# A hybrid decoder layer on 8 cores: split blocks in pairs, rounded seven steps ahead, and the B blocks first

**Profiler page.** How to read it: one execution, slowest core, us unless ns; L and a number is a source line. 1 busy time by engine, 2 the same in 40 slices (tenths; PEclk the granted TensorE clock), 3 DMA queues, 4 the chain that set the end, 5 groups by cost and what they waited for, 6 DMA issues and landing times.

```text
span 1054.8 us, 13687 instructions; the slowest of 8 cores (1045.6 to 1054.8 us)
## 1 busy us (share of the span) xinstructions
PE 842.4 (80%) x5622; PEld 440.6 (42%) x5622; DVE 290.1 (28%) x593; ACT 236.7 (22%) x376; POOL 294.6 (28%) x456
## 2 busy tenths in 40 slices
PE   5699899998998999999997966766666666666664
PEld 5476666666666666656662311211111111111111
DVE  5442425354615343433334403000000000000012
ACT  3133415242523342234242000100000000000000
POOL 1245243534423524254323001222322222300000
PEclk9999899999999999999998998999999999999998
DMA  8999779998898799998999999999999999999998
GB/s 270 339 345 316 247 260 311 327 297 272 288 330 252 261 325 312 323 345 278 321 322 296 343 346 338 341 343 344 334 341 344 343 330 349 344 339 327 334 338 323
DMA packets 47662, 335.86 MB, mean 318 GB/s; under 512 B 5296, under 2 KB 6384, under 8 KB 8048
## 3 DMA queue, kind: packets, MB, share of 16 engines
q1 hardware_dynamic: 47600, 334.98, 94.6%
HBM read 329.90 MB, written 5.06 MB: 318 GB/s over the span
## 4 chain that ended last, share of the span: by engine, by line
DMA 42%; PE 37%; POOL 6%; issue 5%; DVE 4%; ACT 4%; SPq 1%; ACTq 0%; POOLq 0%; DVEq 0%
DMA w_raw<-in_weights 42%; PE acc L673 16%; PE grp L684 6%; PE grp L685 6%; PE grp L686 6%; PE turned L705 1%; ACT w_high L837 1%; POOL state_c L1374 1%; POOL state_s L1372 1%; POOL x_dt_end L1351 1%; ACT x L869 1%; DVE w_low L983 1%; POOL state_add L1371 1%; POOL state_s L1369 1%; ACT conv_in L868 1%
## 5 line engine op out<-in xcount | busy, mean ns | idle before, releaser
L673 PE MATMUL acc<-w_raw,x 128*36 128x512 f32 (+1 forms) x704 | 171.4, 603 | 85.2 <-DMA w_raw<-in_weights 80.7
L684 PE MATMUL grp<-x_pack,w_high 128*128 128x258 f32 x640 | 192.3, 300 | 33.8 <-DVE w_low L983 21.6
L685 PE MATMUL grp<-x_pack,w_high 128*128 128x258 f32 x640 | 188.2, 294 | 0.0
L1303 POOL TENSOR_TENSOR w_low<-w_raw,w_high 128x384 fp32r<-128x384 f32 x81 | 115.5, 1443 | 255.7 <-ACT w_high L837 255.7
L686 PE MATMUL grp<-x_pack,w_low 128*128 128x258 f32 x640 | 186.2, 291 | 0.0
L673 PE MATMUL acc<-w_raw,x_back 128*50 128x512 f32 x704 | 162.1, 596 | 1.9 <-DMA w_raw<-in_weights 1.9
L684 PEld LDWEIGHTS grp<-x_pack,w_high 128*128 128x128 f32 x640 | 126.9, 198 | 64.7 <-DVE w_low L983 39.9
L686 PEld LDWEIGHTS grp<-x_pack,w_low 128*128 128x128 f32 x640 | 128.6, 201 | 0.0
L685 PEld LDWEIGHTS grp<-x_pack,w_high 128*128 128x128 f32 x640 | 127.8, 200 | 0.0
L673 PE MATMUL acc<-w_raw,hidden 128*36 128x512 f32 x344 | 86.2, 610 | 46.2 <-DMA w_raw<-in_weights 46.1
L673 PEld LDWEIGHTS acc<-w_raw,x 128*36 128x36 f32 x704 | 34.6, 115 | 202.1 <-DMA w_raw<-in_weights 149.8
(11 more groups left out here) (207 smaller groups left out, 695.4 us busy)
## 6 DMA issues: line engine op xcount, KB each, us to landing
w_raw<-in_weights SPq DMA_DIRECT2D x306, 1024.0 KB, 12.6
w_raw<-in_weights SPq DMA_DIRECT2D x3, 768.0 KB, 19.5
x_raw<-in_x SPq DMA_DIRECT2D x4, 516.0 KB, 9.9
state_s<-in_state SPq DMA_DIRECT2D x1, 2048.0 KB, 27.8
out_ssm_p<-state_p SPq DMA_DIRECT2D x1, 2048.0 KB, 22.1
out_ssm_s<-state_s SPq DMA_DIRECT2D x1, 2048.0 KB, 24.3
w_raw<-in_weights SPq DMA_DIRECT2D x2, 512.0 KB, 11.4
constants<-in_constants SPq DMA_DIRECT2D x1, 396.0 KB, 15.7
```

The source lines that it names most:

```text
L673: ins = pe.matmul(acc_of(n)[at:at + slab_tokens(n), 0:cols], standing(kind, i, k), raw[:, place_of(s), j * cols:(j + 1) * cols], start=k < ...
L684: pe.matmul(out, whi[:, SPLITS[s] % HIGHS, c], x_pack[:, k, 0, :], start=first, stop=False)
L685: pe.matmul(out, whi[:, SPLITS[s] % HIGHS, c], x_pack[:, k, 1, :], start=False, stop=False)
L1303: pool.tensor_tensor(wlo[:, place_of(s), part], raw[:, place_of(s), part], whi[:, SPLITS[s] % HIGHS, part].bitcast(F32), ALU.subtract).the ...
```

**Old kernel.**

- time, median of 3 runs: 1061.31 us (1059.97 to 1113.07)
- the profiled execution: 1056.93 us, span 1054.8 us on its slowest core
- spans of the cores: 1045.6 to 1054.8 us
- TensorE busy: 842.4 us (80%)
- VectorE, ScalarE, GpSimd busy: 290.1, 236.7, 294.6 us
- moved by DMA: 335.86 MB, mean 318 GB/s
- chain that ended last: DMA 42%, TensorE 37%, GpSimd 6%, issue 5%, VectorE 4%, ScalarE 4%

**Reference program.**

```python
proj = x @ w_in                                   # columns: z | x B C | dt | pool | gate
z, xbc, dt_raw, pool_in, gate_raw = jnp.split(proj, IN_SPLITS, axis=-1)
xbc, new_conv = causal_dwconv(xbc, s_conv, conv_w, conv_b)
xbc = jax.nn.silu(xbc)
...
y, new_ssm = ssd_scan(xs, dt, a, bm, cm, s_ssm)   # needs x, B, dt of all 256 positions
y = gated_rmsnorm((y + d_skip * xs), z, norm_w)
y_a = y @ w_br
y_b, new_pool = pool_mix(pool_in, s_pool, start_pos, w_pool, pool_scale)
mix = (g_a * y_a + g_b * y_b) @ w_out
x1 = layer_norm(ALPHA * x + mix, ln1_g, ln1_b)
h, new_ffn = causal_dwconv(x1 @ w_up, s_ffn, fconv_w, fconv_b)
x2 = layer_norm(ALPHA * x1 + (jax.nn.silu(hg) * hv) @ w_down, ln2_g, ln2_b)
```

**Modification.** The four split blocks of a slab stand as two pairs, each followed by half of the slab's light blocks; the four B blocks of the first run stand back to back directly behind the dt block, and seven light blocks come before the next pair. A split step is rounded (`round_high`, `low_part`) at the place of seven steps earlier, bounded by the four places of `w_high`. The `grp` banks are copied out one step behind the slab's last step, with the convolutions two steps apart behind them, where they were hung behind the next split steps before. The state is loaded behind thirteen weight loads, not six. TensorE makes eight products of a zeroed tile before the first block, the start stages are hung earlier, and the silu of C three steps earlier.

```diff
--- before.py
+++ after.py
@@ -60,6 +60,8 @@
 RING = 7
 BY_DVE = 640
 AHEAD = 4
+LEAD = 7
+WARM = 8
 HIGHS = 4
 HALF = 64
 GTILES = 1 + GT
@@ -75,8 +77,8 @@
 X_SLAB, B_SLAB = D_INNER // WIDE, 2 * D_INNER // WIDE
 PER_B = WIDE // P
 RUNS = (
-    (B_SLAB, (("c", 0), ("c", 1))),
-    (X_SLAB, (("z", 0), ("gate", 0))),
+    (B_SLAB, ()),
+    (X_SLAB, (("c", 0), ("c", 1), ("z", 0), ("gate", 0))),
     (X_SLAB + 1, (("gate", 1), ("pool", 0), ("z", 1))),
     (X_SLAB + 2, (("gate", 2), ("pool", 1), ("z", 2))),
     (B_SLAB + 1, (("branch", 0),)),
@@ -111,9 +113,12 @@
 for _i, _parts in RUNS:
     _split = _slabs("z", _i)
     _light = [b for part in _parts for b in _slabs(*part)]
-    for _n, _b in enumerate(_split):
-        BLOCKS.append(_b)
-        BLOCKS.extend(_light[len(_light) * _n // len(_split):len(_light) * (_n + 1) // len(_split)])
+    if _i == X_SLAB:
+        BLOCKS.extend(_light[:7])
+        _light = _light[7:]
+    for _n in range(2):
+        BLOCKS.extend(_split[2 * _n:2 * _n + 2])
+        BLOCKS.extend(_light[len(_light) * _n // 2:len(_light) * (_n + 1) // 2])
 _behind = len(SLOTS)
 for _part in BEHIND_GROUPS:
     _slabs(*_part)
@@ -188,6 +193,11 @@
 COPIED = np.cumsum([0] + [not v and n not in ORDER for n, v in enumerate(BY_VECTOR)]).tolist()
 LAST = {(what, i): s for s, (what, i, _) in enumerate(STEPS)}
 
+ROUND_AT = {}
+for _k, _s in enumerate(SPLIT_STEPS[1:], 1):
+    _lead = LEAD if _s > LAST["slab", SPLIT_SLABS[0]] else 0
+    ROUND_AT.setdefault(max(_s - _lead, SPLIT_STEPS[max(_k - HIGHS, 0)] + 1), []).append(_s)
+
 
 FFN_ROWS_BEHIND = LOAD_OF[LAST["slab", SLAB_OF["out", 0]]] + RING
 
@@ -216,8 +226,8 @@
     ("dve", "dt_series_end"), ("dve", "dt_steps"), ("dve", "fold_rows"), ("dve", "conv_rows"), ("pe", "dt_turned"), ("dve", "dt_per_token"),
     ("pe", "dt_sums"), ("act", "decay_to_end"), ("dve", "dt_per_channel"), ("pool", "place_pool_rows"))
 AFTER_START = dict(
-    x_to_back=2, dt_bias=2, dt_exponentials=3, dt_ratio=3, dt_series=3, dt_series_end=6, dt_steps=6, fold_rows=10,
-    conv_rows=7, dt_turned=10, dt_per_token=12, dt_sums=14, decay_to_end=16, dt_per_channel=18,
+    x_to_back=2, dt_bias=2, dt_exponentials=3, dt_ratio=3, dt_series=3, dt_series_end=4, dt_steps=5, fold_rows=9,
+    conv_rows=6, dt_turned=7, dt_per_token=8, dt_sums=8, decay_to_end=9, dt_per_channel=9,
     place_pool_rows=14)
 
 
@@ -263,21 +273,21 @@
     at = {e: {} for e in ("pe", "act", "dve", "pool")}
 
     def put(engine, slot, *stage):
-        if engine == "pe" and stage[0] not in FULL_WIDTH and slot in SPLIT_STEPS and slot + 1 in SPLIT_STEPS:
-            slot += 1
+        if engine == "pe" and stage[0] not in FULL_WIDTH and slot in SPLIT_STEPS:
+            while slot + 1 in SPLIT_STEPS:
+                slot += 1
         at[engine].setdefault(slot, []).append(stage)
 
     for engine, name in FIRST_STAGES:
         put(engine, AFTER_START[name], name)
     for n in SPLIT_SLABS:
         begin = anchors(n)
-        spread = 1 if begin["turn"] - begin["first"] < 10 else 2
         for t in range(WIDE // P):
-            put("act", begin["first"], "evacuate", n, t)
-            put("dve", begin["first"] + t * spread, "convolve", n, t)
-        put("pool", begin["first"], "save_rows", n)
+            put("act", begin["end"] + 1, "evacuate", n, t)
+            put("dve", begin["end"] + 2 + 2 * t, "convolve", n, t)
+        put("pool", begin["end"] + 3, "save_rows", n)
         if SLABS[n][1] >= B_SLAB:
-            put("act", begin["first"] + 4 * spread, "silu_b", n)
+            put("act", begin["end"] + 11, "silu_b", n)
     for g in range(G):
         begin = anchors(SLAB_OF["z", X_SLAB + g])
         for engine, name, anchor, offset in GROUP_STAGES:
@@ -306,7 +316,7 @@
         put("dve", summed, "sum_slab", n)
         if kind == "c":
             put("pool", summed + 1, "convolve_c", i)
-            put("act", summed + 5, "silu_c", i)
+            put("act", summed + 2, "silu_c", i)
         elif kind == "z":
             put("act", summed + 2, "silu_z", i)
         elif kind == "gate":
@@ -504,7 +514,7 @@
         ln_rsum, ln_mean, ln_rc, ln_sq, ln_ssum, ln_last_sum, ln_sums_mm, ln_var, ln_sd, ln_rstd, ln_dve, ln_pool = (
             sem(n) for n in ("ln_rsum", "ln_mean", "ln_rc", "ln_sq", "ln_ssum", "ln_last_sum", "ln_sums_mm", "ln_var",
                              "ln_sd", "ln_rstd", "ln_dve", "ln_pool"))
-        acc_clear, fold_ready = sem("acc_clear"), sem("fold_ready")
+        acc_clear, fold_ready, idle_clear = sem("acc_clear"), sem("fold_ready"), sem("idle_clear")
         pool_placed, pool_saved, frows_ready, fconv, fsilu, fh_ready, stored = (
             sem(n) for n in ("pool_placed", "pool_saved", "frows_ready", "fconv", "fsilu", "fh_ready", "stored"))
 
@@ -596,8 +606,10 @@
             for n in range(3, 6):
                 load(n)
             sp.dma_start(pool_rows, A["pool_rows"]).then_inc(pool_in, 16)
+            for n in range(6, 13):
+                load(n)
             sp.dma_start(state, A["state"]).then_inc(st_in, 16)
-            for n in range(6, len(LOADS)):
+            for n in range(13, len(LOADS)):
                 load(n)
                 if n == FFN_ROWS_BEHIND:
                     sp.wait_ge(branch_added, 4 * len(BATCHES))
@@ -815,6 +827,9 @@
                      "x_turned_second": x_turned_second, "y_heads": y_heads, "state": state_of,
                      "y_squares": y_squares, "ln_first_mean": ln_first_mean,
                      "ln_sums": ln_sums}
+            pe.wait_ge(idle_clear, 1)
+            for _ in range(WARM):
+                pe.matmul(turned[:, :], slab_sb[:, 1, 0:P], slab_sb[:, 0], start=True, stop=True)
             for s in range(END):
                 if s < N_STEPS:
                     what, n, part = STEPS[s]
@@ -962,8 +977,8 @@
                 act.activation(x_pack[:, part, 0], x_raw[:, part], ACT.Copy).then_inc(xhi_ready, 1)
             stages_after("act", table, 0)
             for s in range(1, END):
-                if s < N_STEPS and SPLIT[s]:
-                    round_high(s)
+                for r in ROUND_AT.get(s, ()):
+                    round_high(r)
                 stages_after("act", table, s)
 
 
@@ -1264,6 +1279,7 @@
                      "ln_first_total": ln_first_total, "ln_first_centre": ln_first_centre,
                      "ln_first_squares": ln_first_squares, "ln_last": ln_last, "ln_variance": ln_variance,
                      "ln_scale": ln_scale, "ffn_gate": ffn_gate}
+            dve.memset(slab_sb, 0.0).then_inc(idle_clear, 1)
             dve.memset(zt[:, :, :, R:N], 0.0)
             dve.memset(gt[:, :, R:N], 0.0)
 
@@ -1279,8 +1295,8 @@
                 dve.tensor_tensor(x_pack[:, part, 1], x_raw[:, part], x_pack[:, part, 0].bitcast(F32), ALU.subtract
                                   ).then_inc(xlo_ready, 1)
             for s in range(1, END):
-                if s < N_STEPS and SPLIT[s]:
-                    low_part(s)
+                for r in ROUND_AT.get(s, ()):
+                    low_part(r)
                 stages_after("dve", table, s)
 
 
@@ -1432,9 +1448,10 @@
                      "window_means": window_means, "place_pool_rows": place_pool_rows,
                      "save_pool_rows": save_pool_rows, "ln_scale": ln_scale, "ffn_rows": ffn_rows,
                      "ffn_convolve": ffn_convolve}
+            low_part(0)
             for s in range(END):
-                if s < N_STEPS and SPLIT[s]:
-                    low_part(s)
+                for r in ROUND_AT.get(s, ()):
+                    low_part(r)
                 stages_after("pool", table, s)
```

**After the run.** Slower: a run takes 2.6% more time than it did.

| | before | changed |
|---|---|---|
| median time | 1061.09 us | 1092.34 us |
| lowest | 1059.97 us | 1083.76 us |
| spans of the cores in the profiled execution | 1045.6 to 1054.8 us | 1069.5 to 1098.8 us |

The ratio is 1.026 (95% interval 1.0224 to 1.0295): slower by 2.6%. In some executions, whatever the kernel, the cores of one die show a lower granted clock and take some per cent longer; I therefore read core 1, which kept its clock in the profiled execution of the changed kernel (mean 0.964), beside core 1 of before (0.973), and give the lowest time where a median is made of such executions. The spans of core 1 are 1069.5 and 1052.2 us, a difference of 17.3 us.

A forecast was written before the change was run, and what follows sets the result against it. TensorE was taken to bound the first 580 us, except DMA at the start, and DMA the part from about 600 us. Savings of 22 - 6 + 8 = 24 us gave 1037 us, range 1020 to 1058.

The forecast's parts named there:

- TensorE sets the pace in the first 580 us: First 580 us: TensorE busy 47.5 of 50 us with the ring full, so its saved waiting should come off the end.
- Waits for the low parts and the banks, 22 of 31 us removed: First part: TensorE waited 21.6 us for low parts and 9.5 us for grp banks; 22 of 31 us should go.
- 6 us come back: First part: ScalarE waiting for blocks seven steps ahead, and GpSimd's low parts queued behind state work, return 6 us.
- B blocks first save 8 us at the start: Start, where DMA sets the pace: heavy B work while the ring fills, and later state, save 8 of 9 idle us.
- Pairs cost little: Paired split blocks: two light blocks take TensorE 3.61 us against about 6 us of DMA; seven ring places carry the imbalance.
- The 11.9 us wait for x stays: At the start: TensorE's 11.9 us wait for x was expected to remain unchanged.
- The strongest way to the other side: Held ScalarE and GpSimd queues delay scan stages, some 5 us more in each of eight groups: 1077 us; slower given 0.07.

**Why the prediction was wrong.**

Main cause of the measured time: split steps are rounded seven steps, three and a half blocks, ahead in ScalarE's order, while of the ring's seven blocks mostly three or four are landed and unused. ScalarE waits for a block that hasn't landed, and the copies of finished accumulators, out of which TensorE turns the light slabs, stand behind that wait in ScalarE's order; TensorE misses them for 42.1 us in the first 600 us, against 1.5 us in the kernel before (all these readings are of core 1). With three steps instead of seven the kernel took 1049.6 us instead of 1092.3 (lowest 1045.3 instead of 1083.8), and with seven steps but the copies hung three steps earlier 1051.1 us (lowest 1038.9); seven steps alone put into the kernel before made it 1096.5 us.

Point by point:

- "TensorE sets the pace in the first 580 us, and what is saved there comes off the end." Right in the main: what core 1 had lost after 152 blocks (12.6 us) was still lost at the end (17.3 us), and with the copies moved it was 32.0 us ahead of the kernel before there and still 26.7 us at the end.
- "Waits for the low parts and the banks, 22 of 31 us removed." Right: the waits for `w_low` went from 19.1 to 5.9 us and those for the x banks from 9.1 us to none, 22.3 us.
- "6 us come back, because ScalarE now waits for blocks seven steps ahead and GpSimd's low parts queue." This is the step that failed. The mechanism was named, its size missed by seven: 42.1 us of waits ahead of turning a slab against 1.5 us, all through ScalarE and none through GpSimd. It was priced without asking how many blocks are landed ahead of TensorE. In the kernel before, three or four were landed when TensorE ended a block, at 105 of the 140 blocks from the 11th on: just the distance that the rounding asks for.
- "B blocks first save 8 us at the start." This term failed too. The first eleven blocks were done at 61.4 us instead of 67.0 us, but after the same 23 blocks the changed kernel was 8.4 us behind (116.1 against 107.7 us). The long stall explains only a part: without it, with the copies moved, the 23 blocks were done at 110.5 us, still 2.8 us behind. With the first two runs of blocks and the start stages in their old order and all else changed, the kernel took 1076.2 us. Which part of the new front costs these 2.8 us stays open.
- Not in the sum at all: the clock. TensorE's clock was at its lower level for 47.8 us of the first 600 instead of 34.1 us. For 9.4 us of that TensorE was idle in the long stall; it worked at the lower clock for 35.9 us instead of 31.6 us, so against the kernel before this cost only about 2 us. The waits of 1.8 to 3.4 us in that kernel were followed by the lower clock as well, and a change that removes waits gets this back: see the account below.
- "Pairs cost little." Nothing speaks against it: with three steps and the same pairs, 152 blocks were done at 528.1 us instead of 559.9 us in the kernel before.
- "The 11.9 us wait for x stays." The profile shows 0.4 us, because the eight products of a zeroed tile now fill that time; the dt block was done at 17.9 instead of 19.3 us, so little was won.
- "The strongest way to the other side: in-order queues of ScalarE and GpSimd, held by blocks that haven't landed, delay the scan's stages by some 5 us in each of eight groups, 1077 us." The mechanism is what happened, and the 40 us were near the 42.1 measured; but it held up the copies of light slabs and not the scan's stages, and only through ScalarE. The time lies 15 us above it, in part because it still counted the saving at the start.

An account of core 1, from the end of the dt block to the end of the 152nd block: 554.6 us against 540.6 us, 14.0 us more. TensorE was idle for 53.4 us instead of 38.7 us and busy for 501.2 instead of 501.9 us; the start gave 1.4 us back, which leaves the 12.6 us. Another 4.7 us were lost behind that, among light blocks that DMA bounds; why is open. With the copies moved the same stretch took 510.8 us: 23.4 us idle and 487.4 us busy. So the copies behind the roundings cost 30.0 us of idle time and 13.8 us of slower work, of which the lower clock is 12.5 us, by half of the time that TensorE worked at it.

The Trainium skill, "PSUM — Partial Sum Buffer", section "Engine vs sequencer instructions", says that the queues of ScalarE, VectorE and GpSimd are strictly first in, first out. The trace agrees: the copy, whose slab TensorE had finished at 58.0 us, ran at 73.67 us, behind the rounding that ended at 71.3 us.

**What to carry to other kernels.**

A prefetch distance in an in-order engine is to be set against what the ring has landed, not against what the ring holds: here seven blocks of ring gave three or four. If it is longer, whatever the engine owes to others should stand ahead of the instruction that may wait for DMA; moving the copies three steps gave back as much as giving up four steps of distance (core 1: 1025.5 and 1024.8 us, against 1069.5 us). When work is pulled ahead, list what now stands behind it in each engine and when each of those is due.

**What the runs showed of the hardware that was not expected.**

- A stall costs more than its length. In the stretch 60 to 75 us of the changed kernel, TensorE was busy for 2.0 us and the granted clock was 0.67, that is at its lower level of 1.2 GHz for part of it; in the 5 us behind it the clock was still 0.64. Behind the 13.0 us stall TensorE worked for 4.2 us at the lower level, by my estimate 2 us more. Without the stall the same stretch was granted 1.00. Waits of only about 3 us (3.41 us at 174 us) were followed by the lower clock too: sixteen records in 4.88 us. The Trainium skill, "TensorE: Matmul & The Clock Gate", section "HAM oscillation — how this bites in real kernels", tells of a kernel whose waits for DMA throttle the clock anew in each tile of its loop. The trace agrees in kind, though TensorE waited for a copy and not for DMA: nine of the twelve waits ahead of `turned` in the first 600 us were followed by a stretch at the lower clock.
- The cores of the changed kernel lie further apart: in one execution, with mean clocks of 0.955 to 0.967, its spans were 1064.3 to 1082.0 us, 18 us apart, where those of the kernel before were 1045.6 to 1054.8 us, 9 us apart. The time is that of the slowest core, so this is part of the 31 us by which the median rose, beside the 17.3 us of core 1, which itself took 1077.4 us in that execution. The stalls alone are not the reason: with the copies moved the spans of one execution were 1019.4 to 1037.0 us, again 18 us apart, and with seven steps alone in the kernel before, where TensorE is idle no less, they were 10 to 14 us apart in three executions. It seems to go with the new order of blocks or what came with it; why was not tried.
- The releaser of 29.1 us of waits was given as "issue", nothing that the profile shows; the engine's own neighbours in the timeline, and moving the copy, named it.
